# First two tiles of a hybrid RG-LRU and mLSTM layer: other PSUM banks and another order of evictions, sums and scans

**Trace summary.** How to read it: one execution, slowest core, us unless ns; L and a number is a source line. 1 busy time by engine, 2 the same in 40 slices (tenths; PEclk the granted TensorE clock), 3 DMA queues, 4 the chain that set the end, 5 groups by cost and what they waited for, 6 DMA issues and landing times.

```text
span 630.8 us, 10649 instructions; the slowest of 8 cores (628.4 to 630.8 us)
## 1 busy us (share of the span) xinstructions
PE 604.8 (96%) x3903; PEld 539.8 (86%) x3903; DVE 475.1 (75%) x1079; ACT 354.0 (56%) x657; POOL 18.6 (3%) x42
## 2 busy tenths in 40 slices
PE   3979989999999999999999999999899999999995
PEld 3969978998999989989989979877788888888884
DVE  4699797697695887876976989889976656665554
ACT  5678467366474583573652876675455544455432
POOL 3001000000000000000000000000000000000000
PEclk9989978999999999999999999999999999999998
DMA  8953011210110210110015212385565555555511
GB/s 220 333 176 129 7 67 69 68 57 14 68 69 1 68 69 0 68 69 1 2 60 176 72 64 69 112 256 203 165 216 183 200 199 187 179 175 196 200 68 67
DMA packets 18635, 72.54 MB, mean 115 GB/s; under 512 B 2580, under 2 KB 2580, under 8 KB 16536
## 3 DMA queue, kind: packets, MB, share of 16 engines
q1 hardware_dynamic: 18584, 71.87, 34.3%
HBM read 70.81 MB, written 1.05 MB: 114 GB/s over the span
## 4 chain that ended last, share of the span: by engine, by line
PE 84%; DVE 7%; DMA 4%; ACT 2%; issue 2%; SPq 1%; DVEq 0%; ACTq 0%
PE ps L466 62%; PE ps L778 9%; PE ps L779 4%; DMA wv_raw<-w_in 2%; PE ps L585 2%; PE ps L656 2%; DMA wx_raw<-w_in 2%; PE ps L642 1%; DVE xc L1420 1%; DVE dn_lo L1755 1%; ACT on_junk L1164 1%; PE ps L572 0%; DVE wout_lo L1367 0%; PE ps L766 0%; SPq L350 0%
## 5 line engine op out<-in xcount | busy, mean ns | idle before, releaser
L778 PE MATMUL ps<-v_hl,up_hi 128*128 128x512 f32 x240 | 85.7, 397 | 0.0
L1226 ACT ACTIVATE up_hi<-late_raw 128x1024 fp32r<-128x1024 f32 x32 | 34.0, 1061 | 68.4 <-PE ps L466 66.8
L779 PE MATMUL ps<-v_hl,up_lo 128*128 128x256 f32 x240 | 67.3, 280 | 0.0
L466 PE MATMUL ps<-x_hi,wx_hi 128*128 128x256 f32 x224 | 64.0, 286 | 0.0
L466 PE MATMUL ps<-x_hi,wk_hi 128*128 128x256 f32 x224 | 63.0, 281 | 0.0
L466 PE MATMUL ps<-x_lo,wx_hi 128*128 128x256 f32 x224 | 62.9, 281 | 0.0
L466 PE MATMUL ps<-x_lo,wk_hi 128*128 128x256 f32 x224 | 62.9, 281 | 0.0
L466 PE MATMUL ps<-x_hi,wx_lo 128*128 128x256 f32 x224 | 62.7, 280 | 0.0
L466 PE MATMUL ps<-x_hi,wk_lo 128*128 128x256 f32 x224 | 62.6, 280 | 0.0
L466 PE MATMUL ps<-wv_hi,x_hi 128*128 128x512 f32 x128 | 52.9, 413 | 3.7 <-DVE xbuf L1403 3.7
L1776 DVE TENSOR_TENSOR ff_lo<-ff_sq,ff_hi 128x256 fp32r<-128x256 f32 x32 | 13.6, 425 | 55.4 <-ACT ff_hi L1248 55.3
(11 more groups left out here) (322 smaller groups left out, 1687.7 us busy)
## 6 DMA issues: line engine op xcount, KB each, us to landing
late_raw<-w_up SPq DMA_DIRECT2D x32, 512.0 KB, 3.6
late_raw<-w_down SPq DMA_DIRECT2D x32, 512.0 KB, 4.5
x_tok<-xt SPq DMA_DIRECT2D x8, 1024.0 KB, 5.7
x_raw<-xw SPq DMA_DIRECT2D x7, 1040.0 KB, 5.7
late_raw<-w_in SPq DMA_DIRECT2D x9, 512.0 KB, 3.5
late_raw<-w_out SPq DMA_DIRECT2D x8, 512.0 KB, 5.0
wx_raw<-w_in SPq DMA_DIRECT2D x4, 512.0 KB, 9.0
wk_raw<-w_in SPq DMA_DIRECT2D x4, 512.0 KB, 10.9
```

What stands on the lines that cost most here:

```text
L466: ins = nc.tensor.matmul(out_, w, x, start=(start and z == 0), stop=(stop and z == len(pairs) - 1))
L778: nc.tensor.matmul(bank, up_hi[f % RING][:, c, :], v_hl[:, c, :], start=(c == 0), stop=False)
L779: ins = nc.tensor.matmul(bank[:, 0:TS], up_lo[f % RING][:, c, :], v_hl[:, c, 0:TS], start=False, stop=(c == KT - 1))
L1226: nc.scalar.activation(up_hi[f % RING][:], raw_slot(i)[:].rearrange("p (k n) -> p k n", n=P), ACT.Copy).then_inc(sem("up_high"), 1)
```

**Starting point.**

| | before |
|---|---|
| time, median of 3 | 633.19 us |
| profiled execution: time | 632.68 us |
| its span, slowest core (all cores) | 630.8 us (628.4 to 630.8) |
| TensorE busy | 604.8 us (96%) |
| VectorE busy | 475.1 us (75%) |
| ScalarE busy | 354.0 us (56%) |
| mean granted TensorE clock, by core | 0.986 to 0.992 |
| chain that ended last | PE 84%, DVE 7%, DMA 4%, ACT 2%, issue 2% |

**Reference program.**

```python
def rmsnorm(x, g):
    return x * lax.rsqrt(jnp.mean(x * x, axis=-1, keepdims=True) + EPS) * g
...
def hybrid_mixer(u, ...):
    proj = jnp.einsum("bsd,de->bse", u, w_in)
    rg_x, rg_gate, ml_q, ml_k, ml_v, ml_o, ml_i, ml_f = jnp.split(proj, idx, axis=-1)
    rg_xc = causal_depthwise_conv(rg_x, rg_conv_w, rg_conv_b)          # 4 taps
    h_rg = rg_lru(rg_xc, ...)     # r, i = sigmoid(block-diagonal gates of rg_xc); h = a * h + b, a scan over time
    y_rg = rmsnorm(h_rg * jax.nn.gelu(rg_gate), rg_out_gain)
    qk = jax.nn.silu(causal_depthwise_conv(jnp.concatenate([ml_q, ml_k], axis=-1), ml_conv_w, ml_conv_b))
    log_i = ml_i + ml_igate_b
    log_f = jax.nn.log_sigmoid(ml_f + ml_fgate_b)
    h_ml = mlstm_chunkwise(q, k, v, log_i, log_f)   # state C <- decay * C + sum of weighted k v^T, per head
    h_ml = jax.nn.sigmoid(ml_o) * h_ml
    y = jnp.concatenate([y_rg, rmsnorm(h_ml, ml_out_gain)], axis=-1)
    return jnp.einsum("bse,ed->bsd", y, w_out)

h = h + rmsnorm(hybrid_mixer(rmsnorm(h, pre_mix_gain), ...), post_mix_gain)
v = rmsnorm(h, pre_mlp_gain)
h = h + rmsnorm(jnp.square(jax.nn.relu(v @ mlp_w_up)) @ mlp_w_down, post_mlp_gain)
```

**Patch.** In the first tile job 5 (v's second chunk) takes the bank `st_ps`, job 7 the third `unit` bank, and the second tile's 1/rms is spread into `ri_ps[0]`. TensorE does the first tile's decay sums behind the last gates, and in the second tile it has `job(1, 3)` as before ahead of the decay sums, but two gates on each side of v's first chunk; the third tile's first job comes ahead of the spreading of its 1/rms. VectorE evicts both x jobs one after the other, does the first tile's forget gates later and the second tile's earlier, evicts both of the second tile's chunks of v together, and does one pair of scans of each of the first two tiles later. ScalarE makes three of v's high parts behind the first taps and the gate's exponential.

```diff
 kt_ps, st_ps, sm = ps[:, 5, :], ps[:, 6, :], ps[:, 7, :]
-bc_ps = st_ps[:, 0:TS]
-other_bank = {3: kt_ps, JOBS + 1: ri_ps[0], JOBS + 2: ri_ps[1]}
+other_bank = {3: kt_ps, V_JOB + 1: st_ps, JOBS + 1: unit[2], JOBS + 2: ri_ps[1]}
+def bc_ps(t):
+    return (ri_ps[0] if t == 1 else st_ps)[:, 0:TS]
 gate_ps = sm[:, 272:304].rearrange("p (c n) -> p c n", c=NCH)
...
         def bank_of(n):
-            if n in (JOBS + 1, JOBS + 2):
-                pe.wait_ge(sem("ri_taken"), n - JOBS + 2)
+            if n == V_JOB + 1:
+                pe.wait_ge(sem("rstd_copied"), 1)
+            elif n == JOBS + 1:
+                pe.wait_ge(sem("proj_taken"), 3)
+            elif n == JOBS + 2:
+                pe.wait_ge(sem("ri_taken"), NG)
             elif n > 3:
...
                     recurrence_gates(0, 1)
-                if k == 3 * PART_K:
-                    decay_sums(0)
                 if k % PART_K == 0:
...
                 pe.wait_ge(sem("state_made"), 2 * t - 2)
+            if t == 1:
+                pe.wait_ge(sem("ri_taken"), NG - 1)
             for c in range(NCH):
-                ins = nc.tensor.matmul(bc_ps[:, c * P:(c + 1) * P], ones, diag_at[:, c, :], start=True, stop=True)
+                ins = nc.tensor.matmul(bc_ps(t)[:, c * P:(c + 1) * P], ones, diag_at[:, c, :], start=True, stop=True)
             ins.then_inc(sem("bc_mm"), 1)
...
             pe.wait_ge(sem("xc_split"), n + 1)
-            if t == 1:
-                pe.wait_ge(sem("proj_taken"), JOBS + 2 + g % 2)
+            if t == 1 and g == 0:
+                pe.wait_ge(sem("rstd_copied"), 2)
+            if t == 1 and g == 1:
+                pe.wait_ge(sem("proj_taken"), JOBS + 3)
             xh, xl = xc_hi[:, g // 2, g % 2, :], xc_lo[:, g // 2, g % 2, :]
...
         recurrence_gates(0, 3)
+        decay_sums(0)
         job(1, 0)
...
         job(1, 2)
-        for t in range(1, NT):
+        state_terms(0, 0)
+        job(1, 3)
+        decay_sums(1)
+        state_terms(0, 1)
+        recurrence_gates(1, 0)
+        recurrence_gates(1, 1)
+        largest_to_rows(1)
+        job(1, 4)
+        recurrence_gates(1, 2)
+        recurrence_gates(1, 3)
+        spread_stabiliser(1)
+        job(1, 5)
+        keys_to_tokens(1, 0)
+        job(2, 0)
+        spread_rstd(2)
+        gate_sums(2)
+        keys_to_tokens(1, 1)
+        for t in range(2, NT):
             own = t == OWN
-            if t > 1:
+            if t > 2:
                 job(t, 0)
-                state_terms(t - 1, 0)
-                gates_to_tokens(t)
-                job(t, 1)
-                job(t, 2)
-            else:
-                state_terms(0, 0)
-                job(1, 3)
+            state_terms(t - 1, 0)
+            gates_to_tokens(t)
+            job(t, 1)
+            job(t, 2)
             decay_sums(t)
...
             recurrence_gates(t, 1)
-            if t > 1:
-                job(t, 3)
+            job(t, 3)
             if own:
...
                 nc.scalar.activation(rstd_bc[:, t % 2, 0:HIST], rstd_bc[:, (t - 1) % 2, TS:XW], ACT.Copy)
-            nc.scalar.activation(rstd_bc[:, t % 2, HIST:], bc_ps, ACT.Copy).then_inc(sem("rstd_copied"), 1)
+            nc.scalar.activation(rstd_bc[:, t % 2, HIST:], bc_ps(t), ACT.Copy).then_inc(sem("rstd_copied"), 1)
...
         high_of_w(8)
+        first_tap(0, 0)
+        first_tap(0, 1)
+        gate_exp(0)
         high_of_w(9)
-        first_tap(0, 0)
         high_of_w(10)
-        gate_exp(0)
         high_of_w(11)
-        first_tap(0, 1)
+        high_of_x(1)
         first_tap(0, 2)
-        high_of_x(1)
         recurrence(0, 0)
...
         copy_keys(0, 1)
-        for t in range(1, NT):
+        first_tap(1, 0)
+        gate_exp(1)
+        square_tokens(2)
+        high_of_x(2)
+        first_tap(1, 1)
+        first_tap(1, 2)
+        recurrence(1, 0)
+        recurrence(1, 1)
+        first_tap(1, 3)
+        tanh_of_k(1, 0)
+        recurrence(1, 2)
+        recurrence(1, 3)
+        tanh_of_k(1, 1)
+        root_of_x(2)
+        input_roots(1, 0)
+        input_roots(1, 1)
+        copy_keys(1, 0)
+        decay_exps(1)
+        copy_rstd(2)
+        copy_gates(2)
+        copy_keys(1, 1)
+        for t in range(2, NT):
             own = t == OWN
...
                 dve.wait_ge(sem("st_mm"), 2 * t - 2)
-            src = unit[n % 3].rearrange("p (h e) -> p h e", h=NG)
+            src = bank_at(n).rearrange("p (h e) -> p h e", h=NG)
             dst = vk[:, t % 2, c, :, 0:HD]
...
         convolve(0, 0)
+        convolve(0, 1)
         dve.wait_ge(sem("valid_in"), 32)
         gate_values(0)
+        low_of(8)
+        taps(0, 0)
+        low_of(9)
+        low_of_xc(0, 0)
         dve.wait_ge(sem("gate_w_split"), 1)
         nc.vector.tensor_tensor(gate_lo[:], gate_raw[:], gate_hi[:].bitcast(F32), ALU.subtract).then_inc(sem("gate_w_split"), 1)
-        taps(0, 0)
-        convolve(0, 1)
-        low_of(8)
         convolve(0, 2)
-        low_of(9)
-        low_of_xc(0, 0)
         low_of(10)
-        forget_gates(0)
         taps(0, 1)
...
         low_of_xc(0, 1)
+        forget_gates(0)
         low_of_x(1)
...
         weighted_values(0, 1)
-        for t in range(1, NT):
+        convolve(1, 0)
+        gate_values(1)
+        recurrence(0, 0)
+        forget_gates(1)
+        state_update(0, 0)
+        taps(1, 0)
+        convolve(1, 1)
+        convolve(1, 2)
+        low_of_xc(1, 0)
+        taps(1, 1)
+        token_weights(1)
+        state_update(0, 1)
+        recurrence(0, 1)
+        low_of_xc(1, 1)
+        convolve(1, 3)
+        stabiliser(1)
+        taps(1, 2)
+        low_of_x(2)
+        gated_input(1, 0)
+        k_silu(1, 0)
+        taps(1, 3)
+        gated_input(1, 1)
+        k_silu(1, 1)
+        inverse_rms(2)
+        key_weights(1)
+        weighted_values(1, 0)
+        weighted_values(1, 1)
+        recurrence(1, 0)
+        for t in range(2, NT):
             own = t == OWN
             convolve(t, 0)
-            if t == 1:
-                recurrence(0, 0)
-                recurrence(0, 1)
             gate_values(t)
...
             convolve(t, 2)
+            if t == 2:
+                recurrence(1, 1)
             if own:
```

**Outcome.** Run time went down by 1.3%.

The changed kernel takes 0.9869 of the time before, with a 95% interval of 0.9848 to 0.9890: 625.1 us against 633.4 us (here the median of 5 executions), 8.3 us less (7.0 to 9.6). The prediction was 628.2 us, 624.5 to 632.0. Of seven executions of the changed kernel only two, of 625.31 and 624.75 us, had every core at a granted clock of 0.995 or more, and the time is theirs; in the profiled one cores 6 and 7 ran at a lower granted clock than all others (0.95 in the mean) and are left out. What is shown of it is core 2, the core shown of before.

The account below looks back on a forecast made before the run. TensorE sets the time almost everywhere, twice starved by VectorE, with some 9 us recoverable. First-tile wait, second-tile order and half the lost clock together bring the third tile about 5 us earlier: 628.2 us, range 624.5 to 632.0.

Parts of the forecast that it names:

- the clock as a loss of its own: Behind the second stretch, granted clock 0.59 over 9.50 us of work loses 3.9 us; half was to come back.
- The second tile's term: Second tile: a pair of scans (about 2.6 us) leaves VectorE's list ahead of xc's low parts, one eviction comes ahead.
- the low parts of xc, which the gates read: Second tile, VectorE: expected near 85 instead of 85.98 us, so the gates wait some 2.5 us.
- the 1.5 us wait of the maxima: Second tile, TensorE: the maxima's transpose was to wait 1.5 us.
- One gain that it named: Second tile: all of job (1, 3) is done by the time xc's low parts are made; no separate size given.
- the waits would shrink by the order of work: Second tile: reordering was to leave gate waits of some 2.5 us, with the last gates behind v's first chunk.
- The first tile's term: Ahead of the first v matmul: of the 3.74 us wait 2 to 2.5 us come back, the rest becomes other waits.
- TensorE hardly waits from the third tile on: From the third tile on: TensorE hardly waits, so the about 5 us gained by then reaches the end.
- The feared way to a slower time: v's high parts late behind two taps and a table load, clock falling in both stretches: 635.5 us; chance of slower 0.07.

Follow-up runs that it names:

- the first tile's part: Changed banks and first-tile order, with TensorE's, VectorE's and ScalarE's lists from the second tile on as in the kernel before; 0.9983 of the kernel before.
- the second tile's part: The kernel before with only the second tile's lists of TensorE, VectorE and ScalarE as changed, banks and first tile as before; ratio 0.9885, 7.3 us less.

**Why the prediction was right in its direction, and what in it was off.**

The time fell by 8.3 us and the forecast was 5.0 us; the measured time lies in the stated range, near its lower end. The forecast added two terms, 2 to 2.5 us from the first tile and, by the rest of its 5 us, some 2.5 to 3 us from the second. Alone the first tile's part gave 1.1 us and the second tile's part 7.3 us. That the two errors partly cancel is luck.

**Main cause.** The new order of both lists, VectorE's and TensorE's, has the operands of the second tile made before TensorE wants them; before, TensorE kept waiting for them. With the second tile's order alone, put into the kernel before, the time was 7.3 us less (ratio 0.9885), no wait was left there and the clock between 80 and 105 us was 1.00 instead of 0.80 to 0.86. The stretch from the second tile's second job to its state terms, the same matmuls in every kernel, took 47.2 us then, as in the changed kernel; before it took 54.5 to 54.9 us.

**Waits and clock are one loss here, not two.** On core 2 the kernel before waited 1.41 us for the decay sums' input, 0.77 us for a bank and 0.50 us for ScalarE, 2.7 us in all, and a clock of 0.80 over 22.3 us of work lost 4.5 us more: 7.1 us. On core 1 it waited 3.9 us and lost 2.9 us at 0.86: 6.9 us. With the first tile's part alone core 2 waited 6.2 us and lost 1.1 us at 0.94: 7.4 us. VectorE and ScalarE set the pace there, and a lower clock took up time in which TensorE would have waited. The forecast priced the clock as a loss of its own (3.9 us between 90 and 100 us, of which it gave back half), and of the waits only the 1.41 us.

**The second tile's term failed in one step: the low parts of xc, which the gates read, were expected near 85 us, and the gates were to wait 2.5 us for them.** On core 2 they began at 80.81 us and were made by 81.49, and neither this wait nor the 1.5 us wait of the maxima came. The forecast took a pair of scans out of VectorE's list and put an eviction in, but left the list's start where it was. In the profile before, VectorE itself waited for TensorE ahead of this stretch (core 2):

```profile
62.73 0.28 DVE L1478 TENSOR_REDUCE mx<-ps 4x1 f32<-4x128 f32 x1 [0.85 <-PE ps L609]
...
68.69 0.17 DVE L1489 COPY m_bc<-ps 128x8 f32<-128x8 f32 x1 [2.12 <-PE ps L615]
```

With TensorE earlier, it began its second tile at 68.92 us instead of 72.02. Both engines came 3.1 us earlier, and what counts is the distance between them. The step from 85.98 us, where these low parts began before, to 80.81 is these 3.1 us, 2.4 us for the pair of scans (the forecast had 2.6), and 0.5 us for a wait of VectorE's that is gone, less 0.8 us for the eviction. A core without an earlier start shows it too: with the second tile's order alone core 3 began the second tile's second job at 62.85 us (core 2 of before: 62.69), its low parts began at 84.06 us, near the forecast, and the gates, at 86.23 us, did not wait. So 85 us belongs to engines that start as before; the forecast set it against a TensorE that comes 2 to 2.5 us earlier. One gain that it named is none: k's second chunk, job (1, 3), stands ahead of the decay sums in both kernels.

**That the waits would shrink by the order of work was right, and it takes both lists.** With VectorE's and ScalarE's second tile as before, 5.4 us of the gain were lost; with TensorE's as before, 5.1 us. From the kernel with the first tile's part alone (632.3 us, 0.9983 of before), which has neither list, TensorE's new list alone gains 1.8 us and VectorE's with ScalarE's alone 2.1 us, both together 7.2 us. That the last gates stand behind v's first chunk is what TensorE's list brings: with the gates ahead of that chunk it stood 3.54 us for their low parts. On VectorE's side one pair of scans put back cost 2.3 us, and the forget gates and the third eviction put back cost 3.5 us. With the pair of scans in front, the low parts of xc were made at 83.81 us on core 3 instead of 81.43, though TensorE began the decay sums ahead of the gates at the same time (81.36 and 81.39 us). The Trainium skill ("Perfetto Trace Analysis", under "Tensor Engine Instruction (MATMUL, LD_WEIGHTS)") calls VectorE, ScalarE and GpSimd strictly first in, first out; the trace agrees, with these 2.4 us for a pair of scans put ahead.

**The first tile's term was too large.** From the 3.74 us wait ahead of the first v matmul 2 to 2.5 us were to come back: with the first tile's part alone the kernel gained 1.1 us (0.3 to 1.9). The mechanism was seen rightly: VectorE's list up to the next tile's low parts keeps nearly its length (these end at 53.45 us instead of 54.05 on core 2), and TensorE now waits for them, 0.7 to 1.5 us on cores 0 to 5. What was off is the size. The 3.74 us were those of the slowest core, and most others waited 2.1 us. Behind the new wait the second tile's first job took 7.4 us instead of 5.9 on three of these six cores, part of it at a lower clock. In the median over the cores the next job began only 0.4 us earlier than before. Where the second tile was left as before, the third tile was reached no earlier (115.5 us, against 115.4).

**That TensorE hardly waits from the third tile on held, but for 0.9 us**: the pair of scans that moved into the third tile makes k's transposes wait there. The wait is there in every kernel with the new VectorE list of the second tile, and not in the changed kernel with VectorE's old one.

The feared way to a slower time, v's high parts late behind two taps and a table load, showed as waits of 0.4 and 0.9 us for v's low parts on two of the six cores and none on core 2.

**What to carry to other kernels.**

When two engines feed each other in order, look for the margin at each handover, when the operand is made and when it is wanted, and move both lists until all margins are positive: here either list alone gave about 2 us and both gave 7.2. Do the sum for a change upstream by shifting both engines, not one. Where another engine sets the pace, do not add the price of a low clock to that of the waits: the stretch took the same 54.5 to 54.9 us at 0.80 and at 0.86. Read a stall on all cores before it is priced: the one that the page shows may be the worst.

**What the runs showed of the hardware that was not expected.**

What a lower clock costs is not fixed: it depends on what stands behind it. With VectorE's and ScalarE's second tile put back, four cores ran at 0.93 between 80 and 105 us and four at 1.00, and the stretch took 52.3 us on all eight; the cores at 1.00 waited 1.3 us for a bank, the others not. With TensorE's second tile put back no wait stands behind the one of 3.5 us, and there the cores at 0.86 took 53.3 to 53.6 us, those at 0.93 only 52.5.

Nor does each wait bring the lower clock. Two waits of 0.80 and 1.41 us, 3.0 us apart, left the clock at 1.00 on all eight cores and cost 2.3 us. With the forget gates late one wait of 1.42 us was followed by matmuls at 1.2 GHz up to 87.1 us on core 3, and by a clock of 0.93 between 80 and 105 us on three more cores, while on the other four the same wait, and one of 1.3 us behind it, left it at 1.00. In the kernel before, the wait ahead of v was followed by a clock of 0.91 between 40 and 60 us on cores 2 and 7, where it had lasted 3.7 and 3.0 us, and by 1.00 on the six cores where it had lasted 2.1 to 2.3 us; with the second tile's order alone core 2 waited 2.1 us there, and 0.91 followed. So some of the differences by core within one run come from the clock alone: the 7.4 us that the second tile's first job took on cores 0, 1 and 5 of the changed kernel, against 5.9 us on cores 2, 3 and 4.
